# A causal depthwise convolution of 31 taps shared among three engines instead of two

**Trace summary.** One profiled execution on the slowest core, in us unless ns is written; L12 is line 12 of the kernel. 1 busy time (PEld: TensorE's weight loads), 2 busy tenths in 40 slices (PEclk: granted clock), 3 DMA queues, 4 the chain that ended last, 5 costly groups with the idle time before them and its releaser, 6 DMA issues.

```text
span 3251.1 us, 42013 instructions
## 1 busy us (share of the span) xinstructions
PE 3177.8 (98%) x17206; PEld 2446.7 (75%) x17206; DVE 1095.8 (34%) x2329; ACT 674.7 (21%) x1192; POOL 213.6 (7%) x171
## 2 busy tenths in 40 slices
PE   8999999999999999999999999999999999999998
PEld 7888888888888887999789988888545555445444
DVE  4532142184232144754347543441211111111111
ACT  3531122212221034101221023330111111111111
POOL 0110010000010010001110013200000000000000
PEclk9999999999999999999999999999999999999999
DMA  5233344432234432544334433235799999999996
GB/s 225 103 130 139 119 149 150 168 117 104 109 141 153 160 114 100 182 169 146 124 139 169 169 144 130 78 120 212 289 429 428 428 429 429 429 427 428 429 429 261
DMA packets 71236, 715.12 MB, mean 220 GB/s; under 512 B 7968, under 2 KB 7968, under 8 KB 9152
## 3 DMA queue, kind: packets, MB, share of 16 engines
q1 hardware_dynamic: 70416, 710.06, 55.1%
q0 software_dynamic: 688, 3.15, 0.3%
HBM read 712.13 MB, written 1.05 MB: 219 GB/s over the span
## 4 chain that ended last, share of the span: by engine, by line
PE 85%; DMA 10%; DVE 4%; ACT 1%; issue 1%; POOL 0%; SPq 0%; DVEq 0%; ACTq 0%
PE bank L275 38%; PE bank L2114 11%; PE bank L3187 10%; DMA weight_ring<-in_experts 9%; PE bank L294 8%; PE bank L3218 4%; PE bank L3172 2%; PE bank L3164 2%; PE bank L2412 1%; PE bank L1451 1%; DVE residual L1109 1%; PE bank L1215 0%; PE bank L1195 0%; PE bank L748 0%; PE bank L477 0%
## 5 line engine op out<-in xcount | busy, mean ns | idle before, releaser
L275 PE MATMUL bank<-normed_residual,weight_ring 128*128 128x256 f32 x3424 | 753.6, 380 | 0.0
L275 PEld LDWEIGHTS bank<-normed_residual,weight_ring 128*128 128x128 f32 x3424 | 646.7, 190 | 94.0 <-issue 8.5
L275 PE MATMUL bank<-arena,weight_ring 128*128 128x256 f32 x1896 | 420.1, 383 | 4.7 <-ACT arena L1503 3.9
L275 PEld LDWEIGHTS bank<-arena,weight_ring 128*128 128x128 f32 x1896 | 363.6, 192 | 56.1 <-issue 4.8
L3187 PE MATMUL bank<-weight_ring,arena 128*64 128x512 f32 x1024 | 227.9, 593 | 3.8 <-DMA weight_ring<-in_experts 3.8
L3271 DVE TENSOR_TENSOR arena<-bank,arena 128x512 f32<-128x512 f32 x32 | 22.1, 692 | 615.2 <-PE bank L3187 615.2
L294 PE MATMUL bank<-gained_residual,weight_ring 128*128 128x256 f32 x896 | 204.4, 388 | 23.9 <-DVE gained_residual L368 12.0
L3187 PE MATMUL bank<-arena 128*64 128x512 f32 x1024 | 225.2, 592 | 2.3 <-DVE arena L3265 2.3
L3218 PE MATMUL bank<-weight_ring,arena 128*64 128x512 f32 x992 | 219.7, 595 | 0.0
L294 PEld LDWEIGHTS bank<-gained_residual,weight_ring 128*128 128x128 f32 x896 | 173.9, 195 | 51.0 <-DVE gained_residual L368 14.0
L3187 PEld LDWEIGHTS bank<-weight_ring,arena 128*64 128x64 f32 x1024 | 72.5, 137 | 153.7 <-issue 138.4
(11 more groups left out here) (412 smaller groups left out, 3461.0 us busy)
## 6 DMA issues: line engine op xcount, KB each, us to landing
weight_ring<-in_stream SPq DMA_DIRECT2D x290, 1024.0 KB, 4.8
weight_ring<-in_experts SPq DMA_DIRECT2D x126, 2048.0 KB, 18.7
arena<-in_experts SPq DMA_DIRECT2D x66, 2048.0 KB, 19.3
residual<-in_x SPq DMA_DIRECT2D x1, 1024.0 KB, 4.9
arena<-in_mem POOLq DMA_DIRECT2D x1, 1024.0 KB, 5.2
out<-gained_residual SPq DMA_DIRECT2D x4, 256.0 KB, 2.6
constants<-in_con SPq DMA_DIRECT2D x1, 612.5 KB, 7.2
vectors<-in_vec SPq DMA_DIRECT2D x1, 548.5 KB, 6.2
```

The lines of the kernel that those rows point to most:

```text
L275: mm = nc.tensor.matmul(PB[b][:, m * T:m * T + T], l, r, start=(kc == 0), stop=(kc == chunks - 1))
```

**Timings so far.**

| what | value |
|---|---|
| time, median of 3 (lowest to highest) | 3253.78 us (3251.82 to 3256.61) |
| the profiled execution: its time / span | 3253.02 us / 3251.1 us |
| TensorE busy, whole span | 3177.8 us (98%) |
| VectorE / ScalarE / GpSimd busy, whole span | 1095.8 / 674.7 / 213.6 us |
| granted TensorE clock, mean | 0.994 |
| VectorE taps of the feed-forward convolution that read a bank (L1379), 128x255 | 477 ns each |
| GpSimd 128x512 additions of squares (L325) | 1432 ns each, 1267 to 1270 ns in other lines of this shape |

**Task.**

```python
def causal_dwconv(x, w, b):
    # Depthwise causal conv over positions. Output t reads x[t-K+1..t].
    K, C = w.shape
    y = lax.conv_general_dilated(
        x, w[:, None, :].astype(x.dtype), window_strides=(1,), padding=[(K - 1, 0)],
        dimension_numbers=("NWC", "WIO", "NWC"), feature_group_count=C)
    return y + b.astype(x.dtype)

def conformer_conv(h, pw1_w, pw1_b, dw_w, dw_b, ln_g, ln_b, pw2_w, pw2_b):
    u = h @ pw1_w + pw1_b
    a, gt = jnp.split(u, 2, axis=-1)
    c = causal_dwconv(a * jax.nn.sigmoid(gt), dw_w, dw_b)      # K = 31, C = 1024
    c = jax.nn.silu(layernorm(c, ln_g, ln_b))
    return c @ pw2_w + pw2_b
...
x = x + rmsnorm(conformer_conv(rmsnorm(x, g[0]), ...), g[1])
```

**Change tried.** Four tiles on VectorE, three on ScalarE and GpSimd, one on TensorE.

VectorE does tiles 2, 3, 6 and 7; their inputs, the gated products, are written to PSUM banks 4 and 5 instead of SBUF, and the taps read them there. Tiles 0, 1 and 4 are done by products on ScalarE (input times tap, into four rotating buffers in SBUF) and additions on GpSimd (`conv_adds_pool`), tap by tap: first the 30 taps of tiles 0 and 1 together, then the 30 of tile 4. Tile 5 alone stays on TensorE, into bank 6, and the mean goes to bank 7. ScalarE writes 31 diagonal matrices instead of 62. The products stand on ScalarE's queue between the sigmoids, the base taps and the copies of memory pairs. The mean takes the tiles in the order 5, 2, 3, 0, 1, 6, 7, 4.

```diff
--- before.py
+++ after.py
@@ -1166,6 +1166,7 @@
 
         def conf_pool(pool, own):
             sums_pool(pool, own, "b1_1_in")
+            conv_adds_pool(pool)
             sums_pool(pool, own, "b1_1_mix")
 
 
@@ -1349,9 +1350,8 @@
                     nc.scalar.activation(u, u, ACT.Silu).then_inc(sem["sg_ready"], 1)
             if l == 0:
                 act.wait_ge(sem["ff_ready"], 11)
-                for t in range(2):
-                    for k in range(CF_K):
-                        ins = nc.scalar.activation(diag(t, k), ident, ACT.Identity, scale=vec("dw_w", k * 8 + 6 + t))
+                for k in range(CF_K):
+                    ins = nc.scalar.activation(diag(k), ident, ACT.Identity, scale=vec("dw_w", k * 8 + PE_TILE))
                 ins.then_inc(sem["conv_base"], 1)
             else:
                 tables_act(act, 0)
@@ -1418,15 +1418,15 @@
         CIN, CV, SIG, SWEPT1 = 0, 8, 16, 84
         cvt = tiles(CV)
         MEAN = A[:, 20, :]
-        CONV_Q = 3
-        CONV_PART = 13
-
-        def diag(t, k):
-
-            at = (22 if t == 0 else 38) + k // 2
-            if at >= 48:
-                at += 8
-            return A[:, at, k % 2 * P:k % 2 * P + P]
+        DVE_TILES = ((2, 3), (6, 7))
+        POOL_TILES = ((0, 1), (4,))
+        PE_TILE = 5
+        TAP_BANK = {2: PB[4][:, 0:T], 3: PB[4][:, T:512], 6: PB[5][:, 0:T], 7: PB[5][:, T:512]}
+        TAPS, PRODS, CPROD = CF_K - 1, 4, 22
+
+        def diag(k):
+
+            return A[:, 32 + k // 2, k % 2 * P:k % 2 * P + P]
 
         def pw1_swept(p):
             return A[:, SWEPT1 + 2 * p:SWEPT1 + 2 * p + 2, :]
@@ -1444,21 +1444,22 @@
                 for m in range(2):
                     half_pe(pe, "pw1", p, m, ht, ready=h_after("b1_1_in") if p == 2 else None)
             memory_pe(pe, "xa_k1", 2)
-            wait_glu(pe, 3)
+            wait_glu(pe, 2)
             pe.wait_ge(sem["conv_base"], CB0[1])
-            for j in range(2):
-                for s in range(CF_K):
-                    mm = nc.tensor.matmul(PB[4][:, j * T + s:j * T + T], diag(j, CF_K - 1 - s), A[:, CIN + 6 + j, 0:T - s],
-                                          start=(s == 0), stop=(s == CF_K - 1))
-            mm.then_inc(sem["conv_mm"], 1)
+            for k in range(CF_K):
+                mm = nc.tensor.matmul(PB[6][:, k:T], diag(CF_K - 1 - k), A[:, CIN + PE_TILE, 0:T - k], start=(k == 0),
+                                      stop=(k == CF_K - 1))
+            mm.then_inc(sem["mean_mm"], 1)
             memory_pe(pe, "xa_k1", 3)
             memory_pe(pe, "xa_v1", 0)
-            for n, t in enumerate((6, 7, 0, 1, 2, 3, 4, 5)):
-                if t >= 6:
-                    pe.wait_ge(sem["conv_out"], 1)
+            for n, t in enumerate((5, 2, 3, 0, 1, 6, 7, 4)):
+                if t == PE_TILE:
+                    pe.wait_ge(sem["cv_base"], 5)
+                elif t in TAP_BANK:
+                    pe.wait_ge(sem["cv_ready"], 1 if t in DVE_TILES[0] else 2)
                 else:
-                    pe.wait_ge(sem["cv_ready"], t // 2 + 1)
-                mm = nc.tensor.matmul(PB[6][:, 0:T], ones, cvt(t), start=(n == 0), stop=(n == 7))
+                    pe.wait_ge(sem["conv_out"], TAPS if t in POOL_TILES[0] else 2 * TAPS)
+                mm = nc.tensor.matmul(PB[7][:, T:512], ones, cvt(t), start=(n == 0), stop=(n == 7))
             mm.then_inc(sem["mean_mm"], 1)
             memory_pe(pe, "xa_v1", 1)
             norm_pe(pe, "ln")
@@ -1466,8 +1467,8 @@
 
         def conf_base_act(act, q):
             wait_glu(act, q)
-            for j in range(2):
-                ins = nc.scalar.activation(cvt(2 * q + j), A[:, CIN + 2 * q + j, :], ACT.Identity,
+            for j in range(1 if q == PE_TILE // 2 else 2):
+                ins = nc.scalar.activation(cvt(2 * q + j), conv_in(2 * q + j), ACT.Identity,
                                            bias=vec("dw_b", 2 * q + j), scale=vec("dw_w", (CF_K - 1) * 8 + 2 * q + j))
             ins.then_inc(sem["cv_base"], 1)
 
@@ -1487,15 +1488,21 @@
                     ins = nc.scalar.activation(A[:, SIG + 2 * (q % 2) + j, :], src[:, j, :], ACT.Sigmoid,
                                                bias=vec("pw1_b", 8 + 2 * q + j))
                 ins.then_inc(evac[b] if q else sem["swept_gate"], 1)
-                if q < CONV_Q:
+                if q < 3:
                     conf_base_act(act, q)
+                if q:
+                    conv_products_act(act, 10 * q - 10, 10 * q)
+            conf_base_act(act, 3)
+            conv_products_act(act, 30, 40)
             memory_copy_act(act, "xa_k1", 2)
-            act.wait_ge(sem["conv_mm"], 1)
-            for j in range(2):
-                ins = nc.scalar.activation(cvt(6 + j), PB[4][:, j * T:j * T + T], ACT.Identity, bias=vec("dw_b", 6 + j))
-            ins.then_inc(sem["conv_out"], 1)
+            conv_products_act(act, 40, 43)
+            act.wait_ge(sem["mean_mm"], 1)
+            nc.scalar.activation(cvt(PE_TILE), PB[6][:, 0:T], ACT.Identity, bias=vec("dw_b", PE_TILE)).then_inc(sem["cv_base"], 1)
+            conv_products_act(act, 43, 46)
             memory_copy_act(act, "xa_k1", 3)
+            conv_products_act(act, 46, 52)
             memory_copy_act(act, "xa_v1", 0)
+            conv_products_act(act, 52, 60)
             norm_act(act, "ln", cvt, lambda e, t: e.wait_ge(sem["centered"], t // 4 + 1))
             memory_copy_act(act, "xa_v1", 1)
             for t in range(8):
@@ -1516,29 +1523,58 @@
                 b = wait_pair(dve, "pw1", 2 * q + 1)
                 src = bank(b)
             for j in range(2):
-                ins = nc.vector.scalar_tensor_tensor(out=A[:, CIN + 2 * q + j, :], in0=src[:, j, :],
+                ins = nc.vector.scalar_tensor_tensor(out=conv_in(2 * q + j), in0=src[:, j, :],
                                                      scalar=vec("pw1_b", 2 * q + j),
                                                      in1=A[:, SIG + 2 * (q % 2) + j, :], op0=ALU.add, op1=ALU.mult)
             ins.then_inc(evac[b] if q else sem["swept_conv"], 1)
 
-        def conv_taps_dve(dve, own, lo, hi):
-
-            taps = CF_K - 1
+        def conv_in(t):
+            return TAP_BANK[t] if t in TAP_BANK else A[:, CIN + t, :]
+
+        def prod(n):
+            return A[:, CPROD + 2 * (n % PRODS):CPROD + 2 * (n % PRODS) + 2, :]
+
+        def conv_products_act(act, lo, hi):
+
             for n in range(lo, hi):
-                q, s = n // taps, n % taps + 1
+                s = n % TAPS + 1
+                if n == TAPS:
+                    wait_glu(act, 2)
+                if n >= PRODS:
+                    act.wait_ge(sem["conv_out"], n - PRODS + 1)
+                for j, t in enumerate(POOL_TILES[n // TAPS]):
+                    ins = nc.scalar.activation(prod(n)[:, j, s:T], A[:, CIN + t, 0:T - s], ACT.Identity,
+                                               scale=vec("dw_w", (TAPS - s) * 8 + t))
+                ins.then_inc(sem["conv_mm"], 1)
+
+        def conv_adds_pool(pool):
+
+            for n in range(2 * TAPS):
+                own_tiles, s = POOL_TILES[n // TAPS], n % TAPS + 1
+                if s == 1:
+                    pool.wait_ge(sem["cv_base"], own_tiles[0] // 2 + 1)
+                if n:
+                    pool.wait_ge(sem["conv_out"], n)
+                pool.wait_ge(sem["conv_mm"], n + 1)
+                c = A[:, CV + own_tiles[0]:CV + own_tiles[-1] + 1, s:T]
+                nc.gpsimd.tensor_tensor(c, c, prod(n)[:, 0:len(own_tiles), s:T], ALU.add).then_inc(sem["conv_out"], 1)
+
+        def conv_taps_dve(dve, own, n, lo, hi):
+
+            q = DVE_TILES[n][-1] // 2
+            for s in range(lo, hi):
                 if s == 1:
                     wait_glu(dve, q)
                     dve.wait_ge(sem["cv_base"], q + 1)
                 else:
                     own.wait()
-                for j in range(2):
-                    t = 2 * q + j
+                for t in DVE_TILES[n]:
                     ins = nc.vector.scalar_tensor_tensor(
-                        out=cvt(t)[:, s:T], in0=A[:, CIN + t, 0:T - s], scalar=vec("dw_w", (CF_K - 1 - s) * 8 + t),
+                        out=cvt(t)[:, s:T], in0=conv_in(t)[:, 0:T - s], scalar=vec("dw_w", (TAPS - s) * 8 + t),
                         in1=cvt(t)[:, s:T], op0=ALU.mult, op1=ALU.add)
-                    if s < taps:
+                    if s < TAPS:
                         own(ins)
-                if s == taps:
+                if s == TAPS:
                     ins.then_inc(sem["cv_ready"], 1)
 
         def conf_dve(dve, own):
@@ -1547,9 +1583,12 @@
                 scaled_dve(dve, "pw1", p, pw1_swept(p))
             for q in range(4):
                 glu_dve(dve, q)
-                conv_taps_dve(dve, own, CONV_PART * q, CONV_PART * q + CONV_PART if q < 3 else CONV_Q * (CF_K - 1))
-            dve.wait_ge(sem["mean_mm"], 1)
```

(7 more changed lines are left out.)

**Predicted.** The prediction took TensorE to bound the stage, balanced with VectorE: the mean ending 7.6 us earlier, less 2 us for the lower clock, was summed to -5.5 us, giving 3248 us, range 3241 to 3256.

**After the run.** New time over old: 0.9973, so close to no change.

| | before | after |
|---|---|---|
| time, median (lowest to highest) | 3253.78 us (3251.82 to 3256.61) | 3245.75 us (3242.75 to 3247.8) |
| ratio after / before, 95% interval | | 0.9973 [0.9961, 0.9984] |
| the profiled execution: its time / span | 3253.02 / 3251.1 us | 3242.86 / 3241.1 us |
| TensorE busy, whole span | 3177.8 us | 3164.9 us |
| VectorE / ScalarE / GpSimd busy | 1095.8 / 674.7 / 213.6 us | 1067.9 / 703.8 / 270.7 us |

The kernel became 8.0 us faster, 0.27%. TensorE's busy time fell by 12.9 us, about the 12.6 us of 31 diagonal products.

What follows compares the result with a forecast made beforehand.

Steps and rivals of the forecast that it cites:

- the two engines were balanced: Conformer stage before the change: VectorE, its last tap starting at 748.4, is ready just as TensorE reaches the mean at 749.2.
- TensorE reaches the mean at about 736.5: TensorE ahead of the mean: removing half of the diagonal products saves 12.6 us, so it arrives at about 736.5.
- GpSimd's additions end near 744: GpSimd's convolution additions: start near 679, take 63 us with hand-overs, plus two stalls of about 1.3 us, ending near 744.
- The strongest way to a slower kernel: GpSimd additions take 1.45 us plus 0.2 hand-over, end near 755; mean 2 us later, clock 2 us, 3258 us; slower 0.10.
- VectorE idles some 7 us for its base and ends near 743.5: VectorE waits some 7 us for the base of tiles 6 and 7, until about 715; 60 taps end near 743.5.
- ScalarE's queue stalls GpSimd twice by about 1.3 us: GpSimd's additions: two stalls of about 1.3 us, when ScalarE waits for a gated product or a copy.
- The mean ends near 745: End of the mean: only the last tile's product is left of its 3.45 us; 745 instead of 752.6, 7.6 us earlier.
- TensorE idles 5 to 6 us, and the lower clock costs 2 us behind the mean: TensorE around the mean: idles 5 to 6 us; a clock at 0.50 after idling is charged 2 us on the chain.
- The sum was -5.5 us: Whole kernel: the mean's end 7.6 us earlier, less 2 us for the clock, stated as -5.5 us.

**Why the prediction was nearly right.**

The measured gain of 8.0 us (3253.78 to 3245.75 us, ratio 0.9973 with an interval from 0.9961 to 0.9984) comes from the 31 diagonal products that TensorE no longer does, worth 12.6 us, and is cut by waiting for the last tile of the convolution: the stage gained 6.56 us. That the products are the cause is shown by putting 31 such products back on TensorE, with all else as in the kernel after: 3253.29 us, the time of the kernel before. The Conformer stage, taken from its first statistics product to the first product of pw2, was again 111.40 us long, against 104.84 us in the kernel after. That the other half of the change is needed as well is shown by taking 31 products out of the kernel before, with VectorE's six tiles left: 3252.43 us, not distinguishable from before, with TensorE idle for 9.8 us. The prediction had said that the two engines were balanced, and the run bears it out, but that the stage's length came out equal to 0.02 us is in part a coincidence: the mean ended 1.60 us earlier in the stage than before, and the lower clock behind the wait cost the next memory pair 1.59 us.

The prediction went from TensorE's saving over the end of each tile to the mean's end. Times below are on the clock of the trace before, with the 1.33 us taken off by which the stage begins later in the trace after. The cause of the gain was as forecast; several terms on the way were off, and some of the errors cancel.

- TensorE reaches the mean at about 736.5: measured 736.58.
- GpSimd's additions end near 744: measured 743.6. The additions cost about what was said, 57.1 us for 60, 1.26 us for the first and 0.66 for the last. That the end fits so well is partly luck: the additions with their hand-overs took 61.7 us where 63 were forecast, and the stalls 3.3 us where 2.6 were.
- The strongest way to a slower kernel was that GpSimd's additions would take 1.45 us with 0.2 us for each hand-over. They did not: GpSimd's first additions of 510 and 508 elements took 1.26 and 1.27 us, less than 0.1 us apart. The residual additions of VectorE ahead of the stage show a case in which the two engines do slow each other. They read two tiles of SBUF, and in the chain of waits of the kernel after (start us, us, what) they take 0.70 us at first and 1.65 us once GpSimd adds squares, while GpSimd's additions there take 1509 ns on average, 1.63 and 1.64 us for the two beside a residual addition and 1.26 for the third, alone:

```profile
648.22 0.70 DVE residual L1109
...
650.20 1.65 DVE residual L1109
```

```profile
L325 POOL TENSOR_TENSOR arena<-arena 128x512 f32<-128x512 f32 x3 | 4.5, 1509 | 31.2 <-ACT arena L354 31.2
```

  The taps of the new part read one tile from a bank and one from SBUF and took 463 ns on average, against a median of 466 ns before, where GpSimd stood still. The Trainium skill's GPSIMD Engine Reference (section Specifications) says that GpSimd shares its way to SBUF with VectorE and meets contention where a VectorE instruction has two SBUF inputs; the traces agree, with 1.65 against 0.70 us in the one case and no loss in the other. That the banks are what kept the taps free of it is argued and not shown, since no run here read the taps' inputs from SBUF beside GpSimd.
- VectorE idles some 7 us for its base and ends near 743.5: it idled 6.7 us, and its last tap ended at 740.5, 3 us earlier than forecast. This term was mis-sized: the 60 taps began at 714.2 instead of 715 and took 26.3 us instead of 28.5. In the forecast VectorE and GpSimd ended together; in fact GpSimd alone was last. Moving the base forward, so that VectorE's last tap started at 733.2 instead of 741.4, left the stage at 104.83 us and the time at 3245.74.
- ScalarE's queue stalls GpSimd twice by about 1.3 us: there were stalls of 0.96 and 2.38 us, each behind a copy of a memory pair. The second was nearly twice its term, and this is the step that hid most: both stalls were put down as small costs of GpSimd's work, while the second ties the end of the last tile to TensorE. It is the copy of a memory pair that waits for TensorE; the last eight products stand behind it, so the last tile was always ready 7.1 us after that pair, at 745.0 us in the kernel after and at 758.3 where TensorE's pairs came 13.3 us later. With the copy put behind those products the kernel took 3242.21 us, and the stage was 3.91 us shorter than in the kernel after.
- The mean ends near 745: measured 744.7, 7.9 us earlier than before against 7.6 forecast.
- TensorE idles 5 to 6 us, and the lower clock costs 2 us behind the mean: TensorE idled 3.8 us in two pieces, and the clock cost 1.33 us behind the mean, the next memory pair taking 8.24 us instead of 6.91. The granted clock was 0.61 from 745 to 746 us, 0.50 (1.2 GHz) to 748 and 0.84 to 750, so a part of the mean's last product ran at the lower level as well: its two passes took 1.05 us instead of 0.43, which is already counted in the mean's end. The Trainium skill's TensorE: Matmul & The Clock Gate (section What's actually happening) says that TensorE's clock is set between 1.2 and 2.4 GHz by how busy it has been recently; the trace agrees, with 0.50 after the wait and 1.00 from 750 us on.

The sum was -5.5 us (its own terms, 7.6 less 2, give -5.6). The stage gave -6.56 us: 0.3 us more from the mean's end and 0.67 from the clock. The medians gave -8.0. The measured time lies in the stated range of 3241 to 3256 us. The largest chance, one half, stood on the time staying the same and 0.40 on a faster kernel; the interval, 0.9961 to 0.9984, shows a gain, though one of 0.27% only.

The difference between the stage's 6.56 us and the medians' 8.0 lies within the noise: the interval of the ratio is a gain of 5.2 to 12.7 us. The profiled executions differ by more, 10.0 us in span, and 3.2 us of that lie in the stretch between the statistics of the second feed-forward stage and those of the next mixer (245.00 us before, 241.79 after), which has the same instructions and the same wait of 3.1 us in both. Busy times and granted clock in it, before and then after (columns as in the other stretches: PE, PEld, DVE, ACT, POOL, PEclk, DMA share, GB/s):

```profile
1045.00:1055.00 10.00, 6.93 (x27) 5.67 (x26) 4.70 (x13) 1.54 (x3) 1.32 (x1) 0.80 0.42 161
1055.00:1065.00 10.00, 10.00 (x41) 8.52 (x41) 4.11 (x14) 2.18 (x4) 0.00 (x0) 0.85 0.00 0
```

```profile
1040.00:1050.00 10.00, 6.93 (x33) 5.82 (x32) 5.06 (x13) 1.54 (x3) 1.32 (x1) 1.00 0.40 150
1050.00:1060.00 10.00, 10.00 (x48) 8.80 (x47) 3.76 (x13) 2.18 (x4) 0.00 (x0) 1.00 0.00 0
```

TensorE is busy for the same 6.93 and 10.00 us, but does 68 passes before and 81 after: the same idle time was followed by a lower clock in one and not in the other. The Trainium skill's TensorE: Matmul & The Clock Gate (section What's actually happening) notes that the number of matmuls at the cold clock, and their length, vary between runs of one kernel. The two traces here are of two kernels, with 0.80 and 0.85 against 1.00 around an equal wait. Of the eight executions profiled for this document, six have the lower clock behind this wait. The two without it are of the kernel after and of the one with the base moved forward, and both were faster than the medians of their kernels, by 2.9 and 3.9 us; that their other executions had the lower clock there would fit, but is not shown.

With the base early and half of tile 4's taps left out, the stage was 12.60 us shorter than before, 98.80 us, so with every tile ready in time the whole 12.6 us show. The 6.04 us between that and the kernel after split into 3.91 us that come back when the copy is moved (2.56 at the mean's end and 1.33 for the lower clock in the next memory pair, but for rounding) and 2.13 us that remain. With the copy moved TensorE still waits 1.9 us for VectorE's late second group; that this wait is the remainder is read from the trace, as the early base and the moved copy were not run together.

**What to carry to other kernels.**

When two engines end a stage together, take work off both and look in the trace for the engine that ends it next: here nearly half the saving in the stage was lost, 6.04 of 12.60 us, and taking the last tile's products out from behind one copy gave back 3.91. On an in-order queue a copy that waits for the busiest engine also holds everything behind it, so work that ends the stage goes ahead of work that nobody waits for. Measure a change in its own stage as well as in the total, because the clock of an untouched stage moved one profiled execution by 3 us.

**What was not expected of the hardware.**

An idle time of TensorE did not cost the same each time. Behind a wait of 3.1 us in one and the same place the granted clock over the next 10 us was 0.70 or 0.71 in five of the eight traces, 0.83 in one and 1.00 in two. Behind 1.9 us ahead of the mean it stayed at 1.00, behind 3.8 us in two pieces it fell to 0.50 from about 745.2 to 748.6 us, and behind 9.8 us it stood at 0.50 for at least 4 us; there the 32 passes of the next memory pair took 8.50 us (752.22 to 760.72) instead of 6.91.
